# Hybrid decoder layer on one core: the router reads raw h, norm weights are folded into weights and columns, the first expert block is gathered already turned

## The chip, the core and the metric

One core of a Trainium2 chip runs the whole layer in one launch. The metric is the device time in microseconds. The engines are TensorE (PE, with its weight loads PEld), VectorE (DVE), ScalarE (ACT), GpSimd (POOL) and SyncE (SP), which issues nearly all transfers; the transfers run on 16 DMA engines.

## What is computed

A layer over 256 tokens of 1024 features, all float32:

```python
z = _rmsnorm(x, norm1_w) @ w_in
h = x + jnp.concatenate([oa, ob], axis=-1) @ w_out       # gated DeltaNet heads, sliding-window heads
hf = _rmsnorm(h, norm2_w)
logits = hf @ w_router + b_router
top_v, top_e = lax.top_k(logits, 4)                      # of 32 experts
gates = jax.nn.softmax(top_v, axis=-1)
# per expert: act = (clip(up) + 1) * min(gate, 7) * sigmoid(1.702 * gate); y = act @ w_dn + b_dn
out = h + sum of gates * y
```

The weights of the 32 experts are 384 MB of the 428 MB that the program moves.

## The kernel before

The kernel is written by hand, engine by engine, with semaphores; every engine has its own program and runs it in order. Tokens lie in two row tiles (t = 0, 1) of 128.

**Start.** `x` (tile `hx`) is loaded, multiplied by a broadcast copy of `norm1_w` (L721, DVE), and turned by products with `diag`, a diagonal of the reciprocal norms (L724, L1076), so that the turned, normalised rows `xnT` stand in `store`. ACT copies them out of the PSUM banks (L524). Six products of ones (L1070) run on PE ahead of that. Then come the projections with `w_in` in seven 2 MB pieces (L356), as units of 128 or 256 columns (L1126, L1133).

**Middle.** One table of text, `attention_order`, gives the order in which all engines walk through the steps of the two attention groups: digits are DeltaNet steps, S/T/O the window heads, W and X the two halves of the output projection (`project`, L1196, four parts: 0 and 1 for row tile 0, 2 and 3 for row tile 1), A the addition to `x`, R the norm of h, L the turned rows and logits, G the top 4, B the turned gates.

**Router.** For each row tile: squares of h on ACT (L674), square root (L675), reciprocal and two multiplications by norm and `norm2_w` on DVE (L847, L851, written in an order with a stride), eight transposes (L1270), copies (L680), eight products for the logits (L1276), and the top 4 by index, one-hot and sum (L861 to L876). Between them PE runs products that nobody reads (`keep_warm`, L1211).

**Tables.** Tokens of an expert are put into blocks of 64 slots; there are 32 blocks here. Counts, ranks and block boundaries are worked out (L981 to L1013), the first block's rows are gathered by a product with a selection (`SEL`, L1409), copied, turned (L1415), copied again (L1023), and the tables of the later blocks are computed (L1434 to L1441, L1017 to L1020).

**Experts.** A loop over the blocks runs on PE, ACT, DVE and SP. One block on PE: biases (L1465), gate and up (L1472), the output of the block before (`combine`, L1451), the gather of the next block (L1409), turned activations (L1487), turned next block (L1415), down (L1500). An expert's weights are six tiles of 2 MB: tiles 0 to 3 gate/up, 4 and 5 down. Tiles 0 to 2 have two buffers, 3 to 5 one. SP loads ahead: all of expert 0 and tiles 0 to 2 of expert 1 before the loop, the rest inside it. Two of its waits matter here:

```python
sp.wait_ge(lg_psum, T)                              # L395, then tile 2 of expert 1
sp.wait_ge(tab_ready, 6)                            # L398, then the loop
sp.wait_ge(wgu_used, 4 * m + (i + 1 - 4 * lag))     # L412, tile i of the expert after the next
```

`wgu_used` counts the quarters of gate/up that PE has finished, `wdn_used` (L423) the halves of down.

## Time and profile before

| what | us |
|---|---|
| three runs, median (lowest, highest) | 1167.11 (1166.57, 1167.16) |
| profiled execution, its own time | 1168.63 |
| its span, first to last instruction | 1166.7 |
| PE busy in it | 1113.6 |
| DVE busy | 276.9 |
| ACT busy | 193.2 |

Busy time of PE is modelled and says little about the limit; the rate of the transfers, 367 GB/s over the span, is to be read by stage.

### The profile page before, as it was taken

The page shows a single profiled execution, that of the slowest core. Times are in us where ns is not written, and L with a number is a line of the kernel's source. Part 1 is how long each engine was busy: PE and PEld are TensorE (multiplying, and loading weights), DVE is VectorE, ACT ScalarE, POOL GpSimd, SP SyncE. Part 2 cuts the span into 40 slices and gives each one's busy share as a digit, 9 for nine tenths or more (in the row PEclk, how much of TensorE's full clock was granted, in tenths as well). Part 3 has the DMA queues.
Part 4 walks back from the last instruction along what each step waited for, and adds up shares of the span by engine and source line. Part 5 has one row for each costly group of instructions (what it writes and reads, how often), then busy time and mean ns, then how long its engine had stood idle before and what let it go on. Part 6 is the DMA issues. An engine that isn't in the chain of part 4 may idle for free.

```text
span 1166.7 us, 13670 instructions
## 1 busy us (share of the span) xinstructions
PE 1113.6 (95%) x5247; PEld 442.2 (38%) x5247; DVE 276.9 (24%) x621; ACT 193.2 (17%) x313; POOL 8.8 (1%) x31
## 2 busy tenths in 40 slices
PE   7999989999999999999999999999999999999997
PEld 6856755433333333333333333333333333333332
DVE  2643344322222111111111111111111111111112
ACT  3531323301111111111111111111111111111110
POOL 1000000000000000000000000000000000000000
PEclk8999998989999999999999999999999999999999
DMA  9593120669999999999999999999999999999995
GB/s 338 98 365 142 72 91 14 249 249 422 429 429 428 429 430 427 407 421 426 430 430 426 430 430 426 430 430 426 430 430 426 430 430 426 429 430 427 429 430 244
DMA packets 41813, 428.20 MB, mean 367 GB/s; under 512 B 5459, under 2 KB 7844, under 8 KB 17220
## 3 DMA queue, kind: packets, MB, share of 16 engines
q1 hardware_dynamic: 39668, 427.38, 88.1%
q10 hardware_dynamic: 2128, 0.58, 0.2%
q8 instruction: 12, 0.20, 0.1%
q14 instruction: 5, 0.04, 0.0%
HBM read 425.33 MB, written 2.62 MB: 367 GB/s over the span
## 4 chain that ended last, share of the span: by engine, by line
PE 56%; DMA 40%; DVE 2%; ACT 1%; issue 1%; SPq 0%; DVEq 0%
DMA store<-in_w_gate_up_dram 39%; PE bank L1472 22%; PE bank L1500 9%; PE bank L1126 5%; PE bank L1133 4%; PE bank L1300 3%; PE bank L1409 2%; PE bank L1451 2%; PE bank L1196 2%; PE bank L1465 1%; PE bank L1415 1%; ACT conv L707 1%; DMA store<-in_norm_w_dram 1%; PE bank L1076 1%; PE bank L1481 0%
## 5 line engine op out<-in xcount | busy, mean ns | idle before, releaser
L1472 PE MATMUL bank<-store,conv 128*64 128x512 f32 x2048 | 455.6, 597 | 24.8 <-DMA store<-in_w_gate_up_dram 24.8
L1472 PEld LDWEIGHTS bank<-store,conv 128*64 128x64 f32 x2048 | 141.6, 137 | 337.5 <-issue 282.1
L1500 PE MATMUL bank<-store,conv 128*64 128x512 f32 x1024 | 226.8, 595 | 0.9
L1040 DVE TENSOR_SCALAR conv<-bank 128x512 f32<-128x512 f32 x32 | 22.1, 691 | 685.5 <-PE bank L1472 685.5
L1500 PEld LDWEIGHTS bank<-store,conv 128*64 128x64 f32 x1024 | 70.6, 137 | 136.5 <-issue 128.0
L703 ACT ACTIVATE conv<-conv 128x512 f32<-128x512 f32 x32 | 20.1, 630 | 476.6 <-DVE conv L1040 476.6
L1451 PE MATMUL bank<-qkT 64*128 64x512 f32 x264 | 65.6, 615 | 0.7 <-ACT qkT L709 0.7
L1409 PE MATMUL bank<-arena,qkT 128*64 128x512 f32 x264 | 63.9, 605 | 0.0
L709 ACT COPY qkT<-bank 128x512 f32<-128x512 f32 x32 | 18.7, 585 | 251.9 <-PE bank L1500 251.9
L1126 PE MATMUL bank<-store 128*128 128x512 f32 x128 | 56.4, 592 | 0.0
L1133 PE MATMUL bank<-store 128*128 128x256 f32 x192 | 42.7, 380 | 0.7 <-issue 0.7
L703 ACT ACT_TABLE_LOAD x32 | 41.1, 1283 | 3.3 <-DVE qkT L1020 2.8
L1451 PEld LDWEIGHTS bank<-qkT 64*128 64x128 f32 x264 | 22.7, 186 | 43.1 <-issue 41.5
L1133 PEld LDWEIGHTS bank<-store 128*128 128x128 f32 x192 | 36.2, 190 | 7.0 <-issue 2.3
L1465 PE MATMUL bank<-bias,qkT 32*64 32x512 f32 x256 | 35.7, 627 | 0.0
L1050 DVE TENSOR_TENSOR conv<-conv 128x512 f32<-128x512 f32 x32 | 34.4, 1076 | 0.0
L1053 DVE COPY conv<-bank 128x512 f32<-128x512 f32 x32 | 22.1, 691 | 51.3 <-PE bank L1487 51.3
L1126 PEld LDWEIGHTS bank<-store 128*128 128x128 f32 x128 | 23.7, 190 | 26.4 <-issue 26.3
L1300 PE MATMUL bank<-store 128*128 128x128 f32 x200 | 26.9, 289 | 1.9 <-DVE arena L897 1.6
L1300 PEld LDWEIGHTS bank<-store 128*128 128x128 f32 x200 | 25.4, 202 | 5.2 <-issue 2.4
L707 ACT COPY conv<-bank 128x512 f32<-128x512 f32 x32 | 18.7, 585 | 48.2 <-PE bank L1409 48.2
L1409 PEld LDWEIGHTS bank<-arena,qkT 128*64 128x64 f32 x264 | 16.0, 136 | 24.4 <-issue 24.4
(287 smaller groups left out, 604.0 us busy)
## 6 DMA issues: line engine op xcount, KB each, us to landing
store<-in_w_gate_up_dram SPq DMA_DIRECT2D x128, 2048.0 KB, 25.5
store<-in_w_down_dram SPq DMA_DIRECT2D x64, 2048.0 KB, 21.2
store<-in_w_in_dram SPq DMA_DIRECT2D x7, 2048.0 KB, 21.7
store<-in_w_out_dram SPq DMA_DIRECT2D x1, 4096.0 KB, 19.5
bias_by_distance<-store SPq DMA_DIRECT2D x1, 1536.0 KB
store<-in_norm_w_dram SPq DMA_DIRECT2D x2, 512.0 KB, 7.6
bias<-bias_by_distance SPq DMA_DIRECT2D x1, 1024.0 KB, 9.7
out_dram<-hx SPq DMA_DIRECT2D x4, 256.0 KB, 2.2
```

The lines of the kernel that those rows point to most:

```text
L703: act.activation(sg, gt, ACT.Sigmoid, scale=ALPHA).then_inc(sig_ready, 1)
L707: act.copy(xg, bank[6][:]).then_inc(xg_ready, 1)
L1050: dve.tensor_tensor(gt.rearrange("q (c r) -> q r c", c=4), up.rearrange("q (r c) -> q r c", c=4), sg.rearrange("q (r c) -> q r c", c=4), A ...
L1126: ins = mm(dst[:], xnT[:, k, half * P:(half + 1) * P], w[:, k, :], start=k == 0, stop=k == KT - 1)
L1133: ins = mm(dst[:, c * S:(c + 1) * S], w[:, k, c0:c0 + P], xnT[:, k, :], start=k == 0, stop=k == KT - 1)
L1196: last = mm(bank[H_BANK[i]][:], lhsT[:, t * P:(t + 1) * P], wout[:, k, hf * 512:(hf + 1) * 512], start=k == HG, stop=k == HG - 1)
L1300: last = mm(dst[:, c], lhsT(h) if callable(lhsT) else lhsT[:, c], rhs(h) if callable(rhs) else rhs[:, c], start=start, stop=stop)
L1409: last = mm(bank[6][SLOTS * hf:SLOTS * (hf + 1), :], SEL[:, t, :], hn[:, t, hf * 512:(hf + 1) * 512], start=t == 0, stop=t == T - 1)
L1451: last = mm(bank[2 * t + hf][:], SGT[SLOTS * hf:SLOTS * (hf + 1), t * P:(t + 1) * P], yb[SLOTS * hf:SLOTS * (hf + 1), :], start=False, sto ...
L1465: mm(dst[SLOTS * hf:SLOTS * (hf + 1), :], oh_cur[N_EXP * c:N_EXP * (c + 1), :], bgu[N_EXP * c:N_EXP * (c + 1), :], start=True, stop=False)
L1472: last = mm(dst[SLOTS * hf:SLOTS * (hf + 1), :], xgT[:, c:c + SLOTS], store[:, slot_at(k, odd) + c0:slot_at(k, odd) + c0 + 512], start=Fal ...
L1500: last = mm(bank[7][SLOTS * hf:SLOTS * (hf + 1), :], actT[:, c:c + SLOTS], w[:, hf * 512:(hf + 1) * 512], start=f == 0, stop=f == KT - 1)
```

## The change

The norm weights are no longer multiplied into rows. `norm1_w` and `norm2_w` come in as 16 short rows, are turned on PE into columns `w12`, and DVE multiplies the turned x by them while it takes it out of PSUM, in place of ACT's copies. The router's weights are multiplied by `norm2_w` once, PE turns raw h, and the logits are scaled by the reciprocal norm afterwards. The top 4 are found by replacing values. `hn` is now h times its norm in natural order, written by ACT. The first block is gathered directly in turned form (`gather0`), and the columns `w2p` are multiplied in on DVE. The block table and slot tables are computed inside gate/up of block 0, which stands ahead of the loop; SP waits for three tables in place of six. The `keep_warm` products are gone; eleven products of ones stand at the start in place of six.

```diff
-            "W0 T4 X0 O4 1B W1 T5 1C X1 1M A0 O5 W2 1N R0 1D L0 W3 G0 X2 B0 X3 C0 A1 R1 L1 G1")
+            "W0 T4 X0 O4 1B W1 T5 1C X1 1M A0 O5 W2 1N H0 H1 R0 1D L0 W3 G0 X2 M0 B0")
...
-            sp.dma_start(nw[:], norm1_w.to_broadcast([P, D])).then_inc(ld_nw, 16)
+            sp.dma_start(nrows[0:KT, :], norm1_w.rearrange("a (k p) -> (a k) p", p=P)).then_inc(ld_nrows, 16)
+            sp.dma_start(nrows[KT:2 * KT, :], norm2_w.rearrange("a (k p) -> (a k) p", p=P)).then_inc(ld_nrows, 16)
...
-            sp.wait_ge(xn_ready, T)
-            sp.dma_start(nw[:], norm2_w.to_broadcast([P, D])).then_inc(ld_nw2, 16)
             sp.wait_ge(pt_psum, 5)
-            sp.dma_start(wr_rows, w_router[0].rearrange("(h p i) e -> p h i e", p=P, i=4)).then_inc(ld_wr, 16)
+            sp.dma_start(wr, w_router[0].rearrange("(k p) e -> p k e", p=P)).then_inc(ld_wr, 16)
...
             sp.dma_start(tile_dst(2, 1), expert_tile(slice(1, 2), 2)).then_inc(ld_tile[2], 16)
-            sp.wait_ge(tab_ready, 6)
...
-            xt = Tally(act, xnT_ready)
-            for i in range(2 * T):
-                t, q = divmod(i, 2)
-                act.wait_ge(xT_psum, i + 1)
-                xt.mark(act.copy(xnT[:, 4 * q:4 * q + 4, t * P:(t + 1) * P], heads(bank[i][:])))
...
+            def h_sums(t):
+                square_half(t, 0)
+                st.step(act.activation(nrm[:, 0, 4 + t:5 + t], nrm[:, 0, 2 * t:2 * t + 1], ACT.Identity,
+                                       bias=col[:, 0:1], scale=1.0 / D))
+                h_left(t)
+                square_half(t, 1)
+                hs.mark(act.activation(nrm[:, 1, t:t + 1], nrm[:, 0, 2 * t + 1:2 * t + 2], ACT.Sqrt,
+                                       bias=nrm[:, 0, 4 + t:5 + t], scale=1.0 / D))
...
-            dve.wait_ge(ld_nw, 16)
             dve.wait_ge(consts, 9)
-            xr = Tally(dve, xn_ready)
-            for t in range(T):
-                dve.wait_ge(ld_x[t], 16)
-                xr.mark(dve.tensor_tensor(xn[:, t, :], hx[:, t, :], nw[:], ALU.mult))
+            dg = Tally(dve, diag_ready)
+            def rstd_diag(t):
                 dve.wait_ge(x_sq, t + 1)
                 st.step(dve.reciprocal(nrm[:, 1, 2 + t:3 + t], nrm[:, 1, t:t + 1]))
-                xr.mark(dve.tensor_scalar(diag[t], ident[:], nrm[:, 1, 2 + t:3 + t], None, ALU.mult))
+                dg.mark(dve.tensor_scalar(diag[t], ident[:], nrm[:, 1, 2 + t:3 + t], None, ALU.mult))
+            dve.wait_ge(w12_psum, 1)
+            Tally(dve, w12_ready).step(dve.tensor_copy(w12[:], bank[4][:, 0:2 * KT]))
+            xt = Tally(dve, xnT_ready)
+            def turned_x(i):
...
+                t, q = divmod(i, 2)
+                dve.wait_ge(xT_psum, i + 1)
+                xt.mark(dve.tensor_tensor(xnT[:, 4 * q:4 * q + 4, t * P:(t + 1) * P], heads(bank[i][:]),
+                                          wide(w12[:, 4 * q:4 * q + 4], P), ALU.mult))
+            rstd_diag(0)
+            rstd_diag(1)
+            for i in range(2 * T):
+                turned_x(i)
...
+            def router(t):
+                dve.wait_ge(h_sq, t + 1)
+                hrr.step(dve.reciprocal(nrm[:, 1, 2 + t:3 + t], nrm[:, 1, t:t + 1]))
+                dve.wait_ge(lg_psum, t + 1)
+                st.step(dve.scalar_tensor_tensor(out=lg[t][:, 0:N_EXP], in0=bank[4][:, 32 * t:32 * t + N_EXP],
+                                                 scalar=nrm[:, 1, 2 + t:3 + t], in1=brt[:],
+                                                 op0=ALU.mult, op1=ALU.add))
+                st.step(dve.max(top[t], lg[t][:, 0:N_EXP]))
+                st.step(dve.memset(top[t][:, TOP_K:8], -LOWEST))
+                st.step(dve.match_replace(left[t], top[t], lg[t], LOWEST))
+                mr.mark(dve.tensor_scalar(mask[t], left[t][:, 0:N_EXP], 1e38, None, ALU.is_gt))
+                st.mark(dve.tensor_scalar(gone[t], left[t][:, 0:N_EXP], 1e38, -ABSENT, ALU.is_gt, ALU.mult))
+                lm.step(dve.tensor_scalar(nrm[:, 7, t:t + 1], top[t][:, 0:1], -1.0, None, ALU.mult))
...
+                st.step(dve.scalar_tensor_tensor(out=rm[t], in0=bank[1][:, 32 * t:32 * t + N_EXP], scalar=ABSENT,
+                                                 in1=gone[t], op0=ALU.add, op1=ALU.add))
+                sr.mark(dve.tensor_scalar(SEL[:, t, :], slot2[:, 0, :], rm[t][:, 0:1], None, ALU.is_equal))
...
-                dve.wait_ge(xgT_psum, b + 2)
-                dve.tensor_copy(xgT, bank[6][:]).then_inc(xgT_ready, 1)
+                dve.wait_ge(xgT_psum, b + 1)
+                dve.tensor_tensor(xgT.rearrange("p (i h s) -> p i h s", i=4, h=2),
+                                  bank[6][:].rearrange("p (i h s) -> p i h s", i=4, h=2), w2_wide, ALU.mult
...
-            for _ in range(6):
+            for _ in range(11):
...
+            pe.wait_ge(consts, 9)
+            pe.wait_ge(ld_nrows, 32)
+            Tally(pe, w12_psum).mark(tp(bank[4][:, 0:2 * KT], nrows[:], ident[0:2 * KT, 0:2 * KT]))
...
                 for k in range(4):
-                    ins = mm(bank[i][:, k * P:(k + 1) * P], xn[:, t, (4 * q + k) * P:(4 * q + k + 1) * P],
...
+                        pe.wait_ge(hT_right if k else hT_left, t + 1)
+                    ins = mm(bank[4][:, 32 * t:32 * t + N_EXP], hnT[:, (k + 4) % KT, t * P:(t + 1) * P], wr[:, k, :],
+                             start=k == 0, stop=k == KT - 1)
+                lp.mark(ins)
...
+            def gather0(t, h, parts=range(4)):
+                for i in parts:
+                    ins = mm(bank[XG0_BANK[h]][:, i * SLOTS:(i + 1) * SLOTS], hn_rows[t][h][:, i], SEL[:, t, :],
+                             start=t == 0 and i == 0, stop=t == T - 1, skip_group_check=True)
+                return ins
...
+            project(3, range(2))
+            turn(2)
+            hp.mark(project(3, range(2, HG)))
...
+            pe.wait_ge(S_ready, 1)
+            pe.wait_ge(hn_ready, 1)
+            gather0(0, 0)
+            turn(3)
+            logits(1)
+            gather0(0, 1)
+            ranks(1)
+            pe.wait_ge(hn_ready, T)
+            pe.wait_ge(S_ready, T)
+            x0.mark(gather0(1, 0))
+            gather0(1, 1).then_inc(xg_psum, 1)
...
+            def block_table():
+                pe.wait_ge(rt_ready, 1)
+                Tally(pe, nbl_psum).mark(mm(bank[1][0:1, 128:128 + MAXB], col[0:N_EXP, 8:9], oh, start=True, stop=True))
...
+                    if first and k % 4 == 0:
+                        pe.wait_ge(xg0_ready, k // 4 + 1)
...
+                    if first and k == 0:
+                        block_table()
+                    if first and k == 3:
+                        slot_tables()
...
+            gate_up(0, 0)
+            pe.wait_ge(tab_ready, 6)
+            open_mixture(0, (0, 1))
+            open_mixture(1, (0, 1))
+            rest(0)
...
+            with pe.Fori(0, (two_less + 1) >> 1) as pair:
                 expert_block(2 * pair + 1, 1)
-            with pe.If(n_blocks & 1):
...
```

The order on DVE at the start of the program, before (`hx` is x, `arena1` the weighted rows, `nrm` the norms, `sc` the diagonal):

```order
L721 TENSOR_TENSOR arena1<-hx,store 128x1024
L723 RECIPROCAL nrm<-nrm 128x1
L724 TENSOR_SCALAR sc<-ident,nrm 128x128
L721 TENSOR_TENSOR arena1<-hx,store 128x1024
L723 RECIPROCAL nrm<-nrm 128x1
L724 TENSOR_SCALAR sc<-ident,nrm 128x128
```

and now (`w12` the weight columns, bank0 to bank3 the turned x):

```order
L750 COPY w12<-bank4 128x16
L746 RECIPROCAL nrm<-nrm 128x1
L747 TENSOR_SCALAR sc<-ident,nrm 128x128
L746 RECIPROCAL nrm<-nrm 128x1
L747 TENSOR_SCALAR sc<-ident,nrm 128x128
L756 TENSOR_TENSOR store<-bank0,w12 128x4x128
L756 TENSOR_TENSOR store<-bank1,w12 128x4x128
L756 TENSOR_TENSOR store<-bank2,w12 128x4x128
L756 TENSOR_TENSOR store<-bank3,w12 128x4x128
```

The two wide multiplications ahead of the diagonals are gone, and four multiplications behind the turned x have come.

PE after the last part of the output projection, before: from the `keep_warm` products of row tile 1 (L1211, bank3) over counts, ranks and the turned gates to the gather of block 0 (L1409; `ustr`, `ucum` are triangles of ones):

```order
L1211 MATMUL bank3<-conv,ident 128x512 x2
L1397 MATMUL bank4<-qkT,ustr 128x32
L1398 MATMUL bank4<-qkT,ustr 128x32
L1399 MATMUL bank4<-qkT,ones 128x32
L1401 MATMUL bank5<-ones,qkT 32x1 x2
L1211 MATMUL bank3<-conv,ident 128x512
L1419 MATMUL bank7<-ident,qkT 32x128
L1422 MATMUL bank5<-col,ucum 32x1
L1423 MATMUL bank5<-col,ustr 32x1
L1424 MATMUL bank5<-col,ones 1x1
L1427 MATMUL bank4<-ident,qkT 32x128 x2
L1409 MATMUL bank6<-arena1,qkT 64x512 x4
```

and now, from the first gather of block 0 (L1309) to the turned ranks (L1514); L1279 turns h, L1289 makes the logits:

```order
L1309 MATMUL bank0<-qkT,arena1 128x64 x4
L1279 MATMUL bank3<-ident,hx 128x128 x4
L1289 MATMUL bank4<-sc,store 128x32 x8
L1309 MATMUL bank6<-qkT,arena1 128x64 x4
L1296 MATMUL bank1<-qkT,ustr 128x32
L1303 MATMUL bank2<-ones,qkT 32x1 x2
L1309 MATMUL bank0<-qkT,arena1 128x64 x4
L1309 MATMUL bank6<-qkT,arena1 128x64 x4
L1510 MATMUL bank2<-col,ucum 32x1
L1511 MATMUL bank2<-col,ustr 32x1
L1512 MATMUL bank2<-col,ones 1x1
L1514 MATMUL bank3<-ident,qkT 32x128 x2
```

The turning of h and the logits of row tile 1 now stand between the gathers, and no product that nobody reads is left.

PE at the first block's gate/up, before: the last product of the slot tables (L1441), the turned block (L1415), the output biases (L1204), the load of the number of blocks, the biases and all of gate/up (L1472):

```order
L1441 MATMUL bank<-qkT,rep 128x48
L1415 MATMUL bank<-ident,conv 128x128 x4
L1204 MATMUL bank<-gate,store 128x512 x2
L1457 TENSOR_LOAD nbl
L1457 ISA x2
L1515 UNCONDITIONAL_BRANCH
L1515 ISA
L1465 MATMUL bank<-bias,qkT 64x512 x4
L1469 REGISTER_ALU
L1472 MATMUL bank<-store,conv 64x512 x32
```

and now, from the biases (L1555) over the first half of gate/up (L1564) to the first products of the slot tables (L1538 to L1540):

```order
L1555 MATMUL bank<-bias,qkT 64x512 x4
L1564 MATMUL bank<-store,conv 64x512 x4
L1529 MATMUL bank<-store,col 1x48
L1564 MATMUL bank<-store,conv 64x512 x12
L1533 MATMUL bank<-ident,qkT 32x128
L1538 MATMUL bank<-store 128x48
L1539 MATMUL bank<-store,ones 128x48
L1540 MATMUL bank<-store 128x48
```

The block table (L1529) now stands behind the first eighth of gate/up, the turned gates with the slot tables (L1533 and seven products) behind its first half; the number of blocks is loaded only behind block 0.

## Rows read from the trace of the kernel before

**Rows 1.** The page: the span, and GB/s moved in 40 equal slices.
```profile
span 1166.7 us, 13670 instructions
...
GB/s 338 98 365 142 72 91 14 249 249 422 429 429 428 429 430 427 407 421 426 430 430 426 430 430 426 430 430 426 430 430 426 430 430 426 429 430 427 429 430 244
```
**Rows 2.** The chain that ended last, in order of time: start us, us, what.
```profile
1.24 6.55 DMA store<-in_norm_w_dram
7.81 1.22 DVE arena L721
9.49 6.21 PE bank L1076 x32
...
16.42 7.14 PE bank L1133 x32
...
73.58 3.70 PE bank L1300 x32
...
303.20 13.88 PE bank L1472 x64
...
330.71 13.88 PE bank L1472 x64
...
1117.89 25.49 DMA store<-in_w_gate_up_dram
1143.42 3.65 PE bank L1472 x16
```
**Rows 3.** Timeline of the start: start us, us, engine line op, xcount.
```profile
1.29 4.30 PE L1070 MATMUL bank<-ones 128*128 128x256 f32 x12 [1.29 <-POOL ones L448]
8.03 0.29 ACT L518 ACTIVATE nrm<-nrm,col 128x1 f32<-128x1 f32 x1
9.14 0.29 DVE L724 TENSOR_SCALAR sc<-ident,nrm 128x128 f32<-128x128 f32 x1
```
**Rows 4.** Busy time by window at the start: granted clock, DMA share, GB/s stand last.
```profile
9.50:11.00 1.50, 1.50 (x7) 1.50 (x8) 1.47 (x4) 0.00 (x0) 0.00 (x0) 0.50 1.09 356
```
**Rows 5.** Line L356, the first four pieces of w_in: issue to landing.
```profile
DMA to landing us min/median/max: 11.2/18.6/21.7
```
**Rows 6.** Timeline from the last projections to the first gate/up.
```profile
208.93 0.69 DVE L937 TENSOR_TENSOR store<-store,gate 128x512 f32<-128x512 f32 x1
...
212.31 1.94 PE L1276 MATMUL bank<-sc,store 128*128 128x32 f32 x16
...
224.78 0.69 DVE L842 TENSOR_TENSOR hx<-bank,hx 128x512 f32<-128x512 f32 x1 [2.85 <-PE bank L1196]
...
241.31 0.66 PE L1415 MATMUL bank<-ident,conv 128*128 128x128 f32 x4
...
246.27 15.79 PE L1472 MATMUL bank<-store,conv 128*64 128x512 f32 x64
```
**Rows 7.** SP's issues of expert weights, timeline.
```profile
225.18 0.43 SPq L393 DMA_DIRECT2D store<-in_w_gate_up_dram  x1
233.10 0.34 SPq L396 DMA_DIRECT2D store<-in_w_gate_up_dram  x1
252.09 7.19 SPq L414 DMA_DIRECT2D store<-in_w_gate_up_dram  x3
...
271.44 4.18 SPq L424 DMA_DIRECT2D store<-in_w_down_dram  x2
```
**Rows 8.** Busy time by window around the first gate/up, columns as in rows 4.
```profile
240.00:245.00 5.00, 5.00 (x25) 2.64 (x28) 2.27 (x9) 1.52 (x3) 0.00 (x0) 0.82 0.26 108
245.00:250.00 5.00, 5.00 (x18) 1.24 (x12) 0.00 (x0) 0.00 (x0) 0.00 (x0) 0.50 0.00 0
250.00:255.00 5.00, 5.00 (x24) 1.54 (x22) 0.00 (x0) 0.00 (x0) 0.00 (x0) 1.00 0.35 105
```
**Rows 9.** SP's waits: total us, times, longest us.
```profile
SPq L413 <- PE bank L1472: 22.8, 8, 7.4
```
**Rows 10.** Groups by line and shape on DVE: busy us, mean ns.
```profile
L851 DVE SCALAR_TENSOR_TENSOR arena<-hx,nrm,store 128x512 f32<-128x512 f32 x4 | 4.1, 1095 | 0.1
```

More of the change, by code:

```diff
@@ L188, in hybrid_layer @@
         cw = sb("cw", [P, CONV_K, 12])
+        nrows = sb("nrows", [2 * KT, P])
+        w12 = sb("w12", [P, 2 * KT])
+        w2p = sb("w2p", [P, KT])
         nrm = sb("nrm", [P, 8, 32])
@@ L224, in hybrid_layer @@
         yb = qk[:, 0]
+        xg_rows = xg.rearrange("q (p i) -> q i p", i=4)
+        xgT_parts = xgT.rearrange("p (i h s) -> p h i s", i=4, h=2)
+        hn_rows = [[hn[:, t, h * 512:(h + 1) * 512].rearrange("q (p i) -> q i p", i=4) for h in range(2)]
+                   for t in range(T)]
         SGT = qk[:, 1, 0:S]
@@ L834, in _ @@
                     continue
-                if kind in "syfWXLBC":
+                if kind in "syfWXLB":
                     continue
                 if kind == "A":
-                    for hf in range(2):
-                        dve.wait_ge(h_psum, 2 * a + hf + 1)
-                        v = hx[:, a, hf * 512:(hf + 1) * 512]
-                        hr.mark(dve.tensor_tensor(v, bank[H_BANK[2 * a + hf]][:], v, ALU.add))
+                    h_add(a)
+                    continue
+                if kind == "H":
+                    if a % 2:
+                        h_right(a // 2)
@@ L843, in _ @@
                     continue
                 if kind == "R":
-                    dve.wait_ge(h_sq, a + 1)
-                    dve.wait_ge(ld_nw2, 16)
-                    st.step(dve.reciprocal(nrm[:, 1, 2 + a:3 + a], nrm[:, 1, a:a + 1]))
-                    for hf in range(2):
-                        c = slice(hf * 512, (hf + 1) * 512)
-                        hnr.mark(dve.scalar_tensor_tensor(
-                            out=hn[:, a, c].rearrange("q (i p) -> q p i", i=4),
-                            in0=hx[:, a, c].rearrange("q (p i) -> q p i", i=4),
-                            scalar=nrm[:, 1, 2 + a:3 + a],
-                            in1=nw[:, c].rearrange("q (p i) -> q p i", i=4),
-                            op0=ALU.mult, op1=ALU.mult))
+                    dve.wait_ge(ld_wr, 16)
@@ L872, in _ @@
[L872 to L876 removed]
+                    st.mark(dve.memset(lg[0][:, N_EXP:N_EXP + 4], -LOWEST))
@@ L877, in _ @@
+                    st.step(dve.memset(lg[1][:, N_EXP:N_EXP + 4], -LOWEST))
+                    router(a)
+                    shares(a)
+                    continue
+                if kind == "M":
+                    place(a)
                     continue
@@ L975, in _ @@
                                                  bank[7][:, 0:S].rearrange("p (q i) -> p q i", q=2)))
+            st.step(dve.reduce_sum(oh4[:, 0:1], ident[:, 0:P:N_EXP], AX_X))
+            dve.tensor_copy(oh_cur, oh4[:, 0:1].to_broadcast([P, SLOTS])).then_inc(oh_ready, 1)
+            h_add(1)
+            h_right(1)
+            router(1)
+            place(1)
+            nb = Tally(dve, nb_ready)
             dve.wait_ge(cnt_psum, 1)
-            nb = Tally(dve, nb_ready)
-            cnt = bank[5][0:N_EXP, 0:1]
+            cnt = bank[2][0:N_EXP, 8:9]
             st.step(dve.tensor_scalar(more, cnt, float(SLOTS), None, ALU.is_gt))
@@ L1224, in _ @@
                 if kind == "B":
[L1226 to L1227 removed]
+                    pe.wait_ge(o_ready, 6)
                     pe.wait_ge(gates_ready, a + 1)
[L1229 removed]
+                    gtp.mark(tp(bank[7][0:N_EXP, a * P:(a + 1) * P], gates[a], ident[:]))
                     continue
[L1231 to L1235 removed]
+                if kind == "H":
+                    turn(a)
+                    continue
+                if kind == "L":
+                    logits(a)
+                    continue
+                if kind == "M":
+                    ranks(a)
                     continue
```

313 lines of the change are left out of this document (157 added, 156 removed).

## The prediction

> **What bounds the kernel now.** I read the page first: from the tenth slice on the transfers run at 429 or 430 GB/s, and they never return to the 249 of the slices before [rows 1]. Then the chain in order of time, from its end. It closes with a transfer of expert weights, 25.5 us from issue to landing, and the quarter of gate/up that waited for it [rows 2]; what follows is the last block's own work. An expert is six tiles of 2.1 MB, 29.3 us at 430 GB/s. Gate/up of two neighbouring blocks in the early stretch starts at 303.20 and 330.71, so PE can do a block in 27.5 us [rows 2]. So the experts are bound by transfers, and the end moves with the moment from which the transfers run without a pause. Making PE's share of a block shorter would bring nothing; starting the stream earlier brings all of it.
>
> When does it start? SP issues tiles at 225.18 and 233.10, and then nothing until 252.09, when the first quarter of gate/up has freed a buffer [rows 7]. Over 240 to 255 the three windows move 0.54, 0 and 0.53 MB, which is 2.5 us of work at 430 GB/s [rows 8]: the transfers stand still for 12.5 us, from about 241.3 to 253.8. PE is at half clock (0.50) for the middle one of these windows, and gate/up of block 0 takes 15.79 us where a later one takes 13.88 [rows 2, 6, 8].
>
> Ahead of that the chain is PE's with short steps of DVE and ACT, and no transfer after the first [rows 2]. It opens with the broadcast norm weights, which land at 7.8, the multiplication by them, and the turning products, 6.21 us at the granted clock of 0.50, that is 1.2 GHz [rows 2, 4]. Whatever is saved there shifts all that follows.
>
> **The change, part by part** (times on the clock of the profile before).
>
> Start. The wait for the broadcast weights and the multiplication go. What remains in front of the turning products is PE's own queue: the six products of ones end at 5.6 [rows 3], five more are ten passes at 0.22, by 7.14 us for 32 passes [rows 2], so 7.8; then the short rows are turned, DVE copies them, and a reciprocal and a diagonal follow, together about 1.1 with their handovers (the diagonal is 0.29 [rows 3]). The norms are no later: the second square root ends at 8.3 [rows 3]. So turning starts at 8.9 and not at 9.5. Its 32 passes take 3.70 at full clock, by 32 passes of the same shape later [rows 2], against 6.21 at half. PE rests about 1.1 us ahead of them where it rested 3.9, and I take the full clock; they end at 12.6. DVE's multiplication out of PSUM is one 128x512 operation, 0.69 [rows 6], a little more than ACT's copy; three of the four lie beside turning. The projections start at 13.3 instead of 16.42 [rows 2]. The first 2 MB of weights landed at 13.8 (issue at 2.6 plus 11.2 [rows 5]); with 0.5 MB less in front of them at 356 GB/s [rows 4] that is 12.4, plus a few tenths for the small loads that ACT now issues earlier. Bounds: no gain if the clock stays at half, 3.3 at best. I take **3.0**.
>
> Row tile 0's router. Raw h can be turned as soon as it is added; the two strided multiplications, 2 x 1.10 [rows 10], leave the path, but weights times norm, one operation of half that width, and a copy (0.69) join it. Step by step the logits start near 211.0, where they started at 212.31 [rows 6]. PE then also holds the ranks (two short products, 0.4) and one turned half of h (0.45) ahead of the last addition. It moves from 224.78 [rows 6] by only **0.4**; the tiles that wait for it move with it.
>
> Row tile 1, from that addition at 224.4. One gather (0.9), the turned half and the copy bring the logits to 226.8 to 227.8: they no longer wait for table load, norm and two strided multiplications. SP's 233.10 becomes 227.9. Top 4 by seven DVE operations of 0.15 to 0.25, estimated from the row for a multiplication by one column (0.29 on 128 columns [rows 3]), then ranks and selection: 229.9. Two gathers, 231.8; counts and turned ranks, 232.5; biases, 233.4; first gate/up product at **233.4** against 246.27. ACT's norm and exponential lie beside it, and with the keep-warm products gone PE has no queue behind which these wait.
>
> The stream. SP needs the block table, whose product stands behind the first eighth of gate/up (235.4) and whose copy ends at 236.0. From its last wait for tables to its wait for PE it took about 2.6 before (it then waited 7.4 for PE until 252.05 [rows 9, 7], so from 244.65; the tables were done at 242.1). So it is ready at 238.6; PE frees the buffer at 237.1. Three tiles of 4.9 us issued from 224.4 keep the transfers busy until 240.9, and a tile's bytes come 1.7 us after its issue (252.09 to 253.8). So the pause of **12.5** closes with 0.6 to spare. My chain holds some fifteen estimated steps; if they are 10% too short, 1.5 us comes back, so I book **1.0** of loss (bounds 0 and 4). Block 0 has the tables and all output biases inside: its down projection frees a tile 20.7 after the stream's start instead of 19.4 [rows 7], against four tiles of 4.9 in flight: **0.7** of pause.
>
> The loop. Multiplying by `w2p` in place of a copy lies beside the down projection. The next block is turned from operands read with a step of 16 bytes; four such products take 0.66 [rows 6]. DVE's strided operation takes 1.6 times a plain one (1095 ns [rows 10] against 690 [rows 6]); by that 0.4 more per block, within the 1.8 that PE has to spare, but once in the last block: **0.3**.
>
> The Trainium skill, "SBUF — State Buffer", section "Door 1: The DMA port swizzle", says that SBUF is read in lines of 16 bytes and that an access that goes to a new line each time pays. Every weight that `gather0` and the turned blocks load is such an access. No row before has a strided weight load; by the page the loads would be dearer, as in rival 3.
>
> Sum: -3.0 - 0.4 - 12.5 + 1.0 + 0.7 + 0.3 = -13.9. The span goes from 1166.7 to 1152.8, the profiled execution from 1168.6 to 1154.7; the runs shown lie 1.5 lower, median 1167.1, so **1153.2**.
>
> **Rivals.** (1) The forecast, 1150.5 to 1156: 0.60. (2) PE's clock: with keep-warm gone, or after the short rest at the start, 1.2 GHz is granted where I count 2.4. For it speaks that the clock fell at 243 though PE's row reads busy [rows 8]; against it that gathers and logits now follow closely. At the start it costs 3.0 (1156.2), at gate/up 2 of stream start (1155.2), both 1158.2: 0.14. (3) Strided weight loads: 32 in the gathers, 0.1 more each, 3.2 later; 0.6 of it is spare, so 1155.8: 0.12. (4) The stream does not move: buffers free later than I count, or SP waits for a table, and only the start's 3.4 remains: 1163.7. Against it: each release stands in PE's order: 0.06. (5) Slower: the same strided loads in the loop. PE has 1.8 us a block; from there the excess counts 31 times. It becomes slower than now from 0.45 a block above that, 2.3 in all, 0.56 for each of the four turned products, that is 4.4 times the 0.165 that one takes; at 0.65 each it gives 1178. Against it stands 1.6 on DVE: 0.04. (6) Gain and loss cancel within 0.2%: 0.04.
>
> 0.2%, or 2.3 us, is about what a measurement of this kernel can tell from no change. Faster by more: rivals 1 to 4, 0.92; same 0.04; slower 0.04. The range 1150 to 1158.5 holds rivals 1 to 3.
>
> **What the profile would show.** Granted clock 1.0 and about 3.7 us for the turning products, and the first projection at 13.3. The last addition to h at 221.4 (all later times less 3.0), the third tile's issue at 225, the first gate/up product at 230.4, the first issue in the loop at 235.7, and windows at 430 GB/s without a gap from 224 on. Gate/up of the last block should wait for the same kind of transfer as now, and the time from the last landing to the end should be as before within 0.5. I am wrong if a gap above 2 us remains between the third tile and the stream, if the projections start after 15, or if a block takes PE over 29.3.

## The result, and the profile after

Both kernels ran 16 times. The changed kernel takes 1163.67 us in the median (1160.64 to 1165.28), the kernel before 1167.31 (1164.78 to 1169.15): the ratio is 0.9963, 95% interval 0.9954 to 0.9972. It is faster, by 3.6 us where 13.9 were forecast. The profiled execution took 1160.97, with a span of 1159.2 against 1166.7; of the 16 runs five lie near 1161 (the lower group), nine from 1163.6 to 1165.3 (the upper) and two between, at 1162.0 and 1162.2, and the profiled one is of the lower.

The page of the changed kernel, its GB/s in 40 slices:

```profile
span 1159.2 us, 13642 instructions
...
GB/s 325 99 377 129 73 73 14 275 355 382 426 428 429 427 429 429 399 427 431 427 429 430 427 431 427 427 431 427 428 430 426 431 427 427 431 427 428 430 427 245
```

The ninth and tenth slices are where [rows 1] had 249 and 422, now 355 and 382: the stream starts earlier, but runs with gaps. The chain in order of time (start us, us, what):

```profile
9.29 3.84 PE bank L1141 x32
13.96 7.14 PE bank L1198 x32
...
228.78 3.97 PE bank L1309 x16
...
235.55 2.80 PE bank L1564 x8
...
253.22 3.63 PE bank L1269 x8
...
260.51 7.02 PE bank L1596 x32
...
268.56 13.88 PE bank L1564 x64
...
296.07 13.88 PE bank L1564 x64
...
1110.38 25.47 DMA store<-in_w_gate_up_dram
1135.89 3.65 PE bank L1564 x16
```

Against [rows 2], turning takes 3.84 instead of 6.21 and the projections start at 13.96 instead of 16.42; the end is still the same kind of transfer and the same quarter of gate/up, 7.5 earlier, and 23.3 us from the end as before. A block of PE's still takes 27.5 (268.56 to 296.07). SP's issues, which answer to [rows 7] (L403 and L405 are the second and third tile before the loop, L423 and L433 the loop's):

```profile
222.18 0.43 SPq L403 DMA_DIRECT2D store<-in_w_gate_up_dram  x1
225.77 0.34 SPq L405 DMA_DIRECT2D store<-in_w_gate_up_dram  x1
241.37 9.06 SPq L423 DMA_DIRECT2D store<-in_w_gate_up_dram  x3
253.43 0.36 SPq L433 DMA_DIRECT2D store<-in_w_gate_up_dram  x1
264.33 3.76 SPq L433 DMA_DIRECT2D store<-in_w_down_dram  x2
```

and the windows that answer to [rows 8] (granted clock, DMA share and GB/s stand last):

```profile
225.00:230.00 5.00, 4.57 (x27) 4.45 (x26) 1.88 (x13) 3.94 (x5) 0.00 (x0) 0.72 1.03 439
230.00:235.00 5.00, 5.00 (x28) 3.31 (x27) 2.17 (x10) 0.36 (x1) 0.00 (x0) 0.50 1.01 433
235.00:240.00 5.00, 5.00 (x22) 1.46 (x20) 0.88 (x5) 0.00 (x0) 0.00 (x0) 0.76 0.64 269
240.00:245.00 5.00, 4.56 (x24) 1.66 (x21) 0.00 (x0) 0.25 (x1) 0.00 (x0) 1.00 0.51 167
...
260.00:265.00 5.00, 5.00 (x26) 1.96 (x27) 2.03 (x6) 0.00 (x0) 0.00 (x0) 1.00 0.54 228
265.00:270.00 5.00, 5.00 (x28) 1.41 (x26) 0.00 (x0) 0.58 (x1) 0.00 (x0) 1.00 0.94 331
```

Two things are to be seen. The pause of 12.5 us has not closed: against 430 GB/s, the windows from 235 to 245 lose 4.9 us, and those from 260 to 270 another 3.5, where SP waits until 264.33 for the first half of block 0's down projection. And PE runs at half clock (0.50) from about 227 to 237, over the last gathers and the start of gate/up.

### The profile page after: what moved, and what is told of

Its sections match the earlier page's. It is cut to its first block, busy times and chain, and to the rows that moved or that the text cites. A ratio compares the mean times of both kernels' runs of the same rounds, so it can differ in the third digit from the quotient of the medians.

```text
span 1159.2 us, 13642 instructions
## 1 busy us (share of the span) xinstructions
PE 1110.9 (96%) x5258; PEld 451.0 (39%) x5258; DVE 277.1 (24%) x625; ACT 153.3 (13%) x283; POOL 8.1 (1%) x29
## 4 chain that ended last, share of the span: by engine, by line
PE 57%; DMA 39%; DVE 1%; ACT 1%; issue 1%; SPq 0%; DVEq 0%; POOL 0%; POOLq 0%
DMA store<-in_w_gate_up_dram 39%; PE bank L1564 23%; PE bank L1596 8%; PE bank L1191 5%; PE bank L1198 4%; PE bank L1384 3%; PE bank L1262 2%; PE bank L1500 2%; PE bank L1521 2%; PE bank L1555 1%; PE bank L1506 1%; ACT conv L732 1%; PE bank L1309 1%; PE bank L1132 1%; PE bank L1577 0%
## 5 line engine op out<-in xcount | busy, mean ns | idle before, releaser
L1564 PE MATMUL bank<-store,conv 128*64 128x512 f32 x2048 | 455.2, 596 | 24.4 <-DMA store<-in_w_gate_up_dram 24.4
L1564 PEld LDWEIGHTS bank<-store,conv 128*64 128x64 f32 x2048 | 141.3, 137 | 335.3 <-issue 280.4
L1555 PE MATMUL bank<-bias,qkT 32*64 32x512 f32 x256 | 35.7, 627 | 0.0
L1506 PE MATMUL bank<-ident,conv 128*128 128x128 f32 x128 | 23.9, 309 | 3.2
```

Source lines behind the costliest of these rows:

```text
L1506: last = tp(bank[6][:, c * P:(c + 1) * P], xg_rows[:, c], ident[:])
L1555: mm(dst[SLOTS * hf:SLOTS * (hf + 1), :], oh_cur[N_EXP * c:N_EXP * (c + 1), :], bgu[N_EXP * c:N_EXP * (c + 1), :], start=True, stop=False)
L1564: last = mm(dst[SLOTS * hf:SLOTS * (hf + 1), :], xgT[:, c:c + SLOTS], store[:, slot_at(k, odd) + c0:slot_at(k, odd) + c0 + 512], start=Fal ...
```

## The experiments

Theory P, formed from this profile: PE's way to the first half of block 0's down projection (its release of the tile issued at 264.33) sets the end, and it is long because strided weights load slowly, because the clock falls, and because block 0 now holds tables and all output biases. Rivals: only the clock is at fault; or the stream's first issue (241.37) sets the end. In the table, "first" is SP's first issue in the loop, "behind down" the issue behind that half of down, "rest" the span less that issue, all of the profiled run; the clock is its mean. Each ratio is to runs of the kernel before taken beside that run, so that rows compare by ratio better than by median. Runs from e5 on may hold more than one edit; the text says which.

| run | median (runs) | ratio to before, 95% | span | first | behind down | rest | clock |
|---|---|---|---|---|---|---|---|
| before | 1167.31 (16) | 1 | 1166.7 | 252.09 | 271.44 | 895.3 | 0.990 |
| changed | 1163.67 (16) | 0.9963 (0.9954-0.9972) | 1159.2 | 241.37 | 264.33 | 894.9 | 0.993 |
| e1_contiguous | 1160.28 (5) | 0.9941 (0.9928-0.9954) | 1157.6 | 239.85 | 262.80 | 894.8 | 0.993 |
| e2_biases_behind | 1163.27 (5) | 0.9966 (0.9953-0.9979) | 1161.6 | 241.11 | 261.48 | 900.1 | 0.990 |
| e3_table_first | 1162.37 (6) | 0.9954 (0.9941-0.9968) | 1162.9 | 242.95 | 268.19 | 894.7 | 0.989 |
| e4_start_filled | 1162.13 (5) | 0.9954 (0.9941-0.9967) | 1162.7 | 243.24 | 267.89 | 894.8 | 0.989 |
| e5_filled | 1160.54 (6) | 0.9941 (0.9927-0.9956) | 1156.1 | 238.17 | 261.13 | 895.0 | 0.997 |
| e6_start_short | 1160.21 (5) | 0.9936 (0.9923-0.9949) | 1156.9 | 239.10 | 262.06 | 894.8 | 0.993 |
| e7_table_biases | 1161.52 (5) | 0.9951 (0.9938-0.9964) | 1158.8 | 240.21 | 262.10 | 896.7 | 0.993 |
| e8_changed_again | 1163.85 (6) | 0.9963 (0.9951-0.9975) | 1159.1 | 241.33 | 264.29 | 894.8 | 0.993 |
| e9_three_together | 1159.95 (6) | 0.9933 (0.9914-0.9953) | 1156.5 | 236.81 | 261.46 | 895.0 | 0.996 |
| e10_biases_twice | 1171.60 (12) | 1.0028 (1.0017-1.0039) | 1169.0 | 244.10 | 273.75 | 895.2 | 0.987 |
| e11_six_tables | 1166.40 (12) | 0.9988 (0.9977-1.0000) | 1163.6 | 249.30 | 264.23 | 899.4 | 0.992 |
| e12_biases_late | 1158.94 (6) | 0.9924 (0.9905-0.9943) | 1157.6 | 238.41 | 260.71 | 896.9 | 0.994 |
| e13_biases_split | 1158.62 (6) | 0.9926 (0.9913-0.9939) | 1156.0 | 238.35 | 260.64 | 895.4 | 0.994 |
| e14_changed_third | one run, 1164.85 | | 1163.0 | 243.61 | 268.26 | 894.7 | 0.989 |
| e15_changed_fourth | one run, 1163.71 | | 1162.0 | 244.01 | 266.97 | 895.0 | 0.990 |
| e16_changed_fifth | one run, 1164.43 | | 1162.7 | 243.07 | 267.72 | 895.0 | 0.990 |

In 14 of the 18 profiles the rest is 894.7 to 895.4, while the first issue lies anywhere from 236.81 to 252.09: the end goes with the issue behind the first half of down. In most of these kernels both issues move together, so this alone does not tell Theory P from the last rival; two runs further down do.

**Contiguous weights.** `hn` is written in permuted order, so that the gathers and the turned blocks load neighbouring addresses.

```diff
-        xg_rows = xg.rearrange("q (p i) -> q i p", i=4)
+        xg_rows = xg.rearrange("q (i p) -> q i p", i=4)
...
-                hnr.mark(act.activation(hn[:, t, :], hx[:, t, :], ACT.Copy, scale=nrm[:, 1, 2 + t:3 + t]))
+                hnr.mark(act.activation(hn[:, t, :].rearrange("q (h i p) -> q h p i", h=2, i=4),
+                                        hx[:, t, :].rearrange("q (h p i) -> q h p i", h=2, i=4), ACT.Copy,
```

> The changed kernel with hn written by ScalarE in permuted order, so that the first gathers and the turned blocks load their weights from neighbouring addresses instead of with a step of 16 bytes. Theory 1 (strided weight loads cost): one weight load of the gather falls from 329 ns to about 192, the 16 passes behind the last selection take 2.1 us instead of 3.97, the first gate/up product starts 2 us earlier (233.5 instead of 235.5), and the time falls by about 2 us against the changed kernel, to a ratio of about 0.995 against before. Theory 2 (only the clock is at fault, which was 1.2 GHz from 227 to 237): loads are shorter, but the half clock stays as long as it was and the first gate/up product moves by less than 0.7 us; ratio as the changed kernel, 0.996.

One line's instructions in the changed kernel, the strided gathers and the contiguous logits (duration ns min/median/max, first and last start):

```profile
L1309 PEld LDWEIGHTS bank<-qkT,arena x32: 308/329/330, 221.2 to 232.2; 128*128 128x128 f32 x32
...
L1289 PEld LDWEIGHTS bank<-sc,store x32: 186/192/193, 208.5 to 225.4; 128*128 128x128 f32 x32
```

The timeline of the changed kernel from the end of the output projection to gate/up of block 0:

```profile
221.58 1.85 PE L1309 MATMUL bank<-qkT,arena 128*128 128x64 f32 x8
221.78 0.69 DVE L860 TENSOR_TENSOR hx<-bank,hx 128x512 f32<-128x512 f32 x1 [2.61 <-PE bank L1262]
...
225.57 2.10 PE L1309 MATMUL bank<-qkT,arena 128*128 128x64 f32 x8
...
228.78 3.97 PE L1309 MATMUL bank<-qkT,arena 128*128 128x64 f32 x16 [0.43 <-DVE qkT L886]
...
235.48 2.87 PE L1564 MATMUL bank<-store,conv 128*64 128x512 f32 x8
```

The same gathers with contiguous weights (second fence: its timeline):

```profile
L1311 PEld LDWEIGHTS bank<-qkT,arena x32: 190/240/333, 220.7 to 230.3; 128*128 128x128 f32 x32
```

```profile
221.16 1.00 PE L1311 MATMUL bank<-qkT,arena 128*128 128x64 f32 x8
...
227.23 3.65 PE L1311 MATMUL bank<-qkT,arena 128*128 128x64 f32 x16 [0.43 <-DVE qkT L888]
```

Eight passes take 1.00 at full clock where the strided ones took 1.85. But the last 16, at half clock, take 3.65 against 3.97: stride and clock lie over each other there. The first gate/up product comes at 233.6 instead of 235.5 and the issue behind down 1.5 earlier; the median falls by 3.4. Of this, 1.6 shows in the spans of the two profiles; the rest is that none of its five runs fell into the upper group. Both theories hold in part: the loads cost, and the half clock stays.

**Long products in the router's end.** On top of that, four products that nobody reads:

```diff
+                    mm(bank[5][:], ident[:], ones[:].unsqueeze(1).to_broadcast([P, 4, P]), start=True, stop=True)
```

> The kernel with contiguous hn, plus four products of ones with 512 columns that nobody reads, in TensorE's queue between the turning, logits, ranks and gathers of row tile 1. In the contiguous kernel the clock is 1.2 GHz from 225.5 to 236.5. Theory C (the clock falls there because the products in the router's end are short): with the longer products it stays at 2.4 GHz, the gathers take 2.1 instead of 3.65, biases and first eighth 3.6 instead of 5.2, against some 0.9 that the products cost: first gate/up product about 1.5 us earlier than the contiguous kernel's 233.6, first issue in the loop 2 to 2.5 us earlier, time 2 us under it (ratio about 0.9925). Rival (four products don't hold the clock): the stretch stays, the products add about 1 us: 0.995.

Windows of this kernel, then its PE timeline:

```profile
225.00:230.00 5.00, 5.00 (x37) 3.98 (x37) 1.89 (x14) 4.23 (x5) 0.00 (x0) 1.00 1.01 433
230.00:235.00 5.00, 5.00 (x33) 1.88 (x32) 2.23 (x10) 0.36 (x1) 0.00 (x0) 1.00 1.01 433
235.00:240.00 5.00, 5.00 (x26) 1.72 (x26) 0.89 (x5) 0.00 (x0) 0.00 (x0) 1.00 0.91 331
```

```profile
228.88 1.89 PE L1311 MATMUL bank<-qkT,arena 128*128 128x64 f32 x16
```

Here the clock stays at 2.4 GHz and the last 16 passes take 1.89, half of 3.65. From the issue at the end of the output projection (221.82 here, 221.35 in the contiguous kernel) to that behind down it is 39.3 us instead of 41.5. All four profiles with these products (this one and the three of "All together") have 2.4 GHz from 225 to 240, and all 13 profiles of the changed kernel and its variants without them fall to 1.2 GHz there. So the products hold the clock in this stretch, as theory C says. What about them does it is not shown. One more run of this kernel took as little (1158.0 after 1157.9, both at a mean clock of 0.997); the other four took 1159.3 to 1162.8 at 0.996 to 0.992, so that the median did not move. Where the clock fell in those is not known.

**The start.** Two runs changed only it, the first on the changed kernel, the second (its edit below, in part) on the one with contiguous weights.

```diff
-            for _ in range(11):
+            for _ in range(8):
```

> The changed kernel with two more products of ones between the turned norm weights and the turning of x, so that TensorE doesn't rest there. The 16 runs of the changed kernel lie between 1160.6 and 1165.3 with mean granted clocks of 0.993 to 0.987: the dearer ones spent some 9 us more at 1.2 GHz, for some 4 us. Theory S (that happens at the start, in the turning products): the spread collapses to within 1.5 us at about 1161, ratio about 0.9945. Theory G (it happens around the first gate/up): the spread and the ratio stay (0.996 to 0.997).

> The kernel with contiguous hn, with eight products of ones at the start instead of eleven, and the two diagonals ahead of the copy of the turned norm weights on VectorE. In the changed kernel the eleven end at 7.6 to 9.2, later than the first norm (6.9). Theory (the warm-up itself is late at the start): turning begins at about 7.6 instead of 8.7, projections at 12.3 instead of 13.4, time 1 us under the contiguous kernel (0.993). Rival (clock falls in the turning, or the first 2 MB of weights land at 12.3 or later): no gain, or 2 us lost.

Two more products of ones did not hold the runs together (1161.1 to 1164.6): the second group does not come from the turning, which ran in 3.8 us in every profile of the changed start. Eight products, with the diagonals ahead of the copy, start turning at 7.97 instead of 8.71 and give 0.7 us in the span (1156.9 against 1157.6); the medians of the two do not tell them apart.

**Block 0's own products.** The output biases behind the down projection, and the block table ahead of gate/up:

```diff
-            open_mixture(0, (0, 1))
-            open_mixture(1, (0, 1))
             rest(0)
+            open_mixture(0, (0, 1))
+            open_mixture(1, (0, 1))
```

> The changed kernel with the eight output biases (3.7 us on TensorE) moved from ahead of block 0's gather and down projection to behind them. Theory 1: they delay the first half of down and with it the issue of a tile, so that the transfers pause for 3.4 us at 262 to 266; moved, that issue comes at about 260.6 instead of 264.3, the pause closes, and the time falls by 3 to 3.5 us against the changed kernel (ratio about 0.9935). Rival: the stream pauses there for another release (the third quarter of gate/up, or the next block's), and it moves by less than 1 us.

> The changed kernel with the product of the block table ahead of the first gate/up product instead of behind its first eighth. The table is then in SP's hands about 2.8 us earlier, and SP's first issue in the loop waits for the first quarter of gate/up instead. Theory 1 (table and quarter are only 1.1 us apart): first issue at 240.3 instead of 241.4, the time falls by about 1 us (ratio 0.9955). Rival (SP's 2.6 us behind the table are the whole delay): first issue 2.8 us earlier, time 2.8 us lower (0.994).

> The kernel with contiguous hn, with the block table ahead of the first gate/up product, and the output biases of row tile 0 in block 0 behind its gather (where TensorE waits about 1 us for VectorE), those of row tile 1 behind its down projection. Theory 1 (the two pauses of the stream left, 5 us at 238 and 3.4 us at 262, make up the miss): the first issue comes 1 us earlier, the first half of down 2.7 us earlier, and the time falls by 2.5 to 3.5 us under the contiguous kernel's (ratio about 0.9915), if the clock holds behind it. Rival (as with all the biases behind the down projection, the clock falls to 1.2 GHz in the second block's gate/up, and the pause comes back there): within 1 us of the contiguous kernel.

The first moved the issue behind down to 261.48, 2.9 earlier, and lost it a block later. Its windows:

```profile
265.00:270.00 5.00, 5.00 (x16) 1.41 (x14) 0.00 (x0) 0.33 (x1) 0.00 (x0) 0.78 0.99 415
270.00:275.00 5.00, 5.00 (x16) 1.38 (x14) 0.00 (x0) 0.00 (x0) 0.00 (x0) 0.54 0.64 272
275.00:280.00 5.00, 5.00 (x26) 1.64 (x24) 0.00 (x0) 0.00 (x0) 0.00 (x0) 1.00 0.49 170
```

The clock falls in block 1's gate/up, and the next issue waits until 276.52 instead of 272.45. The second brought the first issue from 15.6 to 14.4 us behind the third tile's (242.95 less 228.59), as expected, and nothing at the end that can be told (0.9954 against 0.9963), since the issue behind down did not follow it: it comes 43.6 us behind the end of the output projection, against 42.6. The third gained nothing over the contiguous kernel; its rest is 1.8 longer, with smaller pauses at 252, 263 and 274.

**Which of the two sets the end.** The suspected cost doubled, and the first issue delayed alone:

```diff
+            for _ in range(2):
+                open_mixture(0, (0, 1))
+                open_mixture(1, (0, 1))
```
```diff
-            sp.wait_ge(tab_ready, 3)
+            sp.wait_ge(tab_ready, 6)
```

> The changed kernel with block 0's eight passes of output biases done twice (3.7 us more on TensorE ahead of the first down projection, nothing else touched). Theory P (TensorE's path up to block 0's first half of down sets the end): that issue moves from 264.3 to 268.0 and the time rises by 3.7 us, ratio 0.9995 to 1.000. Rival S (the moment at which the stream of transfers starts, 241.4, sets the end): no change, 0.9963.

> The changed kernel with SP waiting for all six tables again, as before the change, ahead of its loop; TensorE is untouched. The first issue in the loop then comes at about 249.3 instead of 241.4, 8 us later. Theory P: the four tiles in flight last 19.5 us from 251.0, to 270.5, against 266.0 when the next can arrive now: 4.5 us later at most, ratio 1.000. Rival S: the whole 8 us, ratio 1.003. If the bytes' delay behind the issue is hidden, theory P gives 3 us (0.9985).

SP's issues with the biases twice, and then with SP's wait for six tables:

```profile
244.10 9.06 SPq L423 DMA_DIRECT2D store<-in_w_gate_up_dram  x3
256.15 0.36 SPq L433 DMA_DIRECT2D store<-in_w_gate_up_dram  x1
273.75 3.76 SPq L433 DMA_DIRECT2D store<-in_w_down_dram  x2
```

```profile
249.30 1.86 SPq L423 DMA_DIRECT2D store<-in_w_gate_up_dram  x3
253.34 0.35 SPq L433 DMA_DIRECT2D store<-in_w_gate_up_dram  x1
264.23 3.76 SPq L433 DMA_DIRECT2D store<-in_w_down_dram  x2
```

and those of the changed kernel in e15, a profile of the upper group:

```profile
244.01 9.06 SPq L423 DMA_DIRECT2D store<-in_w_gate_up_dram  x3
256.07 0.35 SPq L433 DMA_DIRECT2D store<-in_w_gate_up_dram  x1
266.97 3.77 SPq L433 DMA_DIRECT2D store<-in_w_down_dram  x2
```

Rival S falls in both. The clearest pair is the first fence and the third: the first issue is the same (244.10 and 244.01), the issue behind down is 6.8 later, and so is the end, by 7.0. Doubled biases cost 7.9 us in the median and, against the profile of the lower group, 9.8 in the span, and the span follows the issue behind down (rest 895.2). That is more than the 3.7 of the products, and not by the products alone: this run came to the router's end 1.8 later, the 16 passes took 8.40, and the clock fell once more at 261.5. Eight us of delay at the first issue cost 4.4 in the span (4.5 expected) and 2.7 in the median (4.2 between the lower groups, near 1165.2 and 1161.0, in which six of its 12 runs lie and five of the changed kernel's 16): the stream had a pause of 3.5 to give. Beyond that pause the stream's start does set the end; it is the later of the two that counts.

**All together.** Contiguous weights, long products and short start; then with the output biases behind the loop, VectorE opening the sums with zeros; then half of the biases there.

```diff
-            open_mixture(0, (0, 1))
-            open_mixture(1, (0, 1))
             rest(0)
+            pe.wait_ge(mix_zero, 1)
...
+            open_mixture(0, (0, 1))
+            open_mixture(1, (0, 1))
             with pe.If((two_less + 1) & 1):
```

> Contiguous hn, the four long products in the router's end, and the shorter start, together. In the ten profiles so far the span is the issue of the tile behind block 0's first half of down plus 894.7 to 895.3 us, save for two with a later pause. Theory P (TensorE's path up to that half sets the end): the start gives 1 us and the products 1.5, so the issue comes at about 260 instead of 262.8 and the best runs take about 1157, ratio 0.992 to 0.993, with some runs 3 us above for a stretch at 1.2 GHz elsewhere. Rival (start and products take each other's gain, since the clock falls elsewhere in most runs): 1160, 0.994.

> The three together, and the output biases taken out of block 0: VectorE opens the four sums with zeros, and TensorE adds the biases behind the loop, where it waits for the last expert's weights. Theory P: the first half of down ends 2.9 us earlier (TensorE then waits about 1 us for VectorE there), the next block's gate/up 3.7 earlier, and the time falls by 2.9 to 3.7 us under the three together: about 1153.5 in the best runs, ratio 0.989 to 0.990. Rival (as where they were moved behind the down projection, the pause comes back a block later, or the clock falls there): within 1 us of the three together.

> As the kernel with late biases, but only row tile 0's biases come behind the loop, and row tile 1's stand behind block 0's down projection. In the kernel with late biases the eight passes (3.6 us) ahead of the last block made TensorE late there: its gate/up ran through without a wait for weights, at 1124.0 to 1137.9, about 2 us behind the last landing. Half of them (1.8 us) fits into the 1.8 us by which a block of TensorE's is shorter than one of transfers. Expected: 1.5 to 2 us under the kernel with late biases, ratio about 0.991. Rival: the products behind block 0 bring the pause back in the next block's gate/up, no gain (0.9924).

All three beat both kernels, by 0.67%, 0.76% and 0.74% of before; their intervals overlap. The late biases come 8 passes ahead of the last block, as its chain shows:

```profile
1119.37 3.63 PE bank L1278 x8
...
1124.01 13.88 PE bank L1581 x64
```

Its gate/up runs through without a wait for weights, so that PE is late there. Half of them late takes 1.6 off the span (1156.0), as expected, but nothing off the ratio (0.9926 against 0.9924). None reached what was expected of it (ratios of 0.992 to 0.993, of 0.989 to 0.990, and of 0.991): the clock fell in all three profiles once more, at 242.5 to 247, and in the last two also at 209 to 213, ahead of the router's end.

**The changed kernel's second group.**

> The changed kernel itself, beside the three others on the same chip. Its 16 runs so far lie in two groups, about 1161 and about 1164 to 1165, with mean granted clocks of 0.992 and 0.987 to 0.990. Expected: a median of 1162 to 1164, and, if the profiled run is of the dearer group, one more stretch at 1.2 GHz of 6 to 7 us in or behind block 0's gate/up, which the profiled run of 1160.97 doesn't have.

> The changed kernel itself, one look, for a profile of the dearer group (1164 to 1165, mean clock 0.990). Theory D: a stretch of 6 to 7 us more at 1.2 GHz lies in block 0 or block 1, ahead of the first or second half of down, and makes that issue later by 3 to 4 us. Rival: it lies ahead of the router, and everything is shifted by 3 to 4 us from there on. If the run is of the cheap group (1161): two stretches, as in the two profiles so far.

> The same kernel, one look more, as for the look before. Theory D: a third stretch at 1.2 GHz between 240 and 285 us if the run takes 1163 us or more, none if it takes 1161. Rival: a third stretch before 220.

> The same kernel, one look more, as for the look before. Theory D: a third stretch at 1.2 GHz between 240 and 285 us if the run takes 1163 us or more, none if it takes 1161. Rival: a third stretch before 220.

The profiled run of the first fell in the lower group, the other three in the upper. Windows of the last:

```profile
210.00:215.00 5.00, 5.00 (x15) 2.58 (x15) 1.87 (x12) 4.09 (x5) 0.00 (x0) 0.66 0.02 4
...
245.00:250.00 5.00, 4.56 (x27) 2.46 (x25) 0.80 (x5) 0.26 (x1) 0.00 (x0) 0.88 0.99 423
250.00:255.00 5.00, 5.00 (x20) 1.60 (x18) 0.67 (x3) 0.00 (x0) 0.00 (x0) 0.77 1.05 415
```

Theory D and its rival share it: a part of the additional half clock lies ahead of the router's end (86 to 89, or 210 to 214), another in block 0 (up to 241 instead of 237, or 249 to 253), about 3.4 us each. The issue behind down moves from 264.3 to 267.0, 267.7 and 268.3, and the end with it.

## Why the prediction was wrong, step by step

| moment in us | before | predicted | profile after |
|---|---|---|---|
| turning of x starts | 9.49 | 8.9 | 9.29 |
| projections start | 16.42 | 13.3 | 13.96 |
| last addition to h | 224.78 | 221.4 | 221.78 |
| third tile issued | 233.10 | 225 | 225.77 |
| first gate/up product | 246.27 | 230.4 | 235.48 |
| first issue in the loop | 252.09 | 235.7 | 241.37 |
| issue behind first half of down | 271.44 | 256.4 (20.7 later) | 264.33 |
| end of the span | 1166.7 | 1152.8 | 1159.2 |

Right were the direction, the bound (transfers, in both kernels) and row tile 0's router (0.4 forecast, 0.5 found); the third tile came 0.8 late. The start gave 2.5, not 3.0: the clock was as forecast (3.84 us of turning), but the eleven products of ones ended at 8.3 and not 7.8. Strided loads in the loop cost nothing that shows: the four products take 0.75 us instead of 0.66, but a block still takes 27.5, and the last block's tail is 0.03 longer, not 0.3.

The step that failed is that starting the stream earlier "brings all of it". Of the pause of 12.5, 4.9 us stayed ahead of the loop's first tiles, where 1.0 was booked (at most 4), and 3.5 at block 0's release, where 0.7 was booked. That 0.7 is also not what its own figures give: 20.7 less four times 4.9 is 1.1. The first sign of being wrong came, a gap above 2 us between the third tile and the stream. That the median meets rival 4's 1163.7 is chance: rival 4 has a stream that does not move, and it moved by 10.7.

Behind these two terms stand two stretches of PE's way. **Row tile 1, from the last addition to the first gate/up product: 9.0 forecast, 13.7 found.** I counted 1.9 us for the two gathers behind the selection; they take 3.97. Of the 4.7 us, 2.1 lie there, 1.5 ahead of the selection, where row tile 0's gathers (1.85 and 2.10, one counted, at 0.9) stand on PE before the logits and the ranks, and 1.1 in the turned ranks and biases behind (2.7 against 1.6, at half clock). That was rival 3, strided weights, priced at 0.1 a pass: 0.23 was found against 0.125 contiguous, so the price was right and the forecast did not contain it. And it was rival 2, half clock, over these gathers, the biases and the first eighth of gate/up. Made contiguous and held at full clock, the way from the end of the output projection to the issue behind down shrinks from 42.6 to 41.5 and to 39.3; moving the biases takes 2.7 off it (39.9 against 42.6). Added up, that would make 36.6, where 35.0 (256.4 less 221.4) was forecast. No run shows the sum: with all of it together (e12 and e13) the way takes 38.7, as the clock falls again at 243 to 247 and PE waits 1.0 us for VectorE ahead of the down projection. The 1.6 that would be left was not taken apart.

The Trainium skill, "SBUF — State Buffer", section "Door 1: The DMA port swizzle", says that an access which crosses to a new 16-byte line each time pays; the 329 ns of a strided load against 192 agree. The Trainium skill, "TensorE: Matmul & The Clock Gate", section "LDWEIGHTS (loading the stationary operand)", sets the time of a load by its columns alone; with 128 columns in both, the measurement decides, and it says 1.7 times.

**Block 0, from its first gate/up product to the release: 26.0 forecast, 28.85 found, 25.17 before.** The slot tables lie inside gate/up (17.7 us to its end against 15.7 before, though that ran longer at half clock), and the output biases take 3.63 where `combine`, with nothing yet to add, took 2.0, by the row of the kernel before:

```profile
261.99 1.99 PE L1451 MATMUL bank<-qkT 64*128 64x512 f32 x8
```

No run took the tables out of gate/up; their 2.4 us (243.75 to 246.13 on PE) are read from the profile alone. I booked 0.7 for this, from the stream's side: tiles in flight against a release. The fault behind both terms is the same. I took the pause of 12.5 us as the thing to close and gave PE's way one line of slack, but before the change the stream and PE were in balance: the bytes behind the release came at 273.1 (271.44 plus 1.7), and the four tiles in flight lasted until 273.4 (253.8 plus four times 4.9). The stream's start moved by 10.7 us and PE's release by 7.1, and the span shows the lesser of the two, 7.5 with the rest of the stream.

The profiled executions differ by 7.7, the medians by 3.6. Of that loss 1.3 is the kernel before, whose profiled run lay above its median. The other 2.7 is the changed kernel: its profiled run is of the lower group, and the three profiles of the upper hold some 7 us more at 1.2 GHz. Why a run falls into one group or the other stays open.

## What to carry to other kernels

Where transfers with few buffers are the bound, an earlier start of the stream is worth no more than the move of the release that it meets next: follow both the engine that fills and the engine that frees to that tile, before and after. Price a moved transpose by how its operand is laid out: the weight loads of a product are worth contiguous columns even if another engine must write them with a stride. And when products that only held the clock are taken out, count the small products behind them at half clock as well, and judge by several runs.

## What the runs showed of the hardware

The strided loads bound the gathers at either clock: 1.85 us for 8 passes at 2.4 GHz, 3.97 for 16 at 1.2, with loads of 308 to 330 ns throughout; only contiguous ones halve with the clock (3.65 and 1.89 for 16). The clock fell at about 227 with PE's row at 4.57 of 5.00 busy, on gathers, logits and transposes of 32 to 128 columns, so a busy PE row does not vouch for the clock. With four products of 512 columns among them it stayed at 2.4 GHz there in four profiles of four, and in three of the four it fell later, at 242.5 to 247. And the 22 passes of ones at the start took from 6.4 to 8.0 us between runs, though their granted clock reads 1.00: a pass took from 379 ns up to 796, and the turning of x started at 8.71 to 10.29 accordingly.
